# Recurrence levels with queries packed on their own partitions and a product for each head

**Profiler page.** The page is one execution under the profiler, slowest core; times in us unless marked ns, Lnnn a source line. Parts: engine busy times, 40 slices in busy tenths (PEclk is TensorE's granted clock), DMA queues, the critical chain, the costliest instruction groups (busy, mean ns, idle before and its releaser), DMA issues.

```text
span 4922.8 us, 75651 instructions
## 1 busy us (share of the span) xinstructions
PE 4554.2 (93%) x25798; PEld 3849.4 (78%) x25798; DVE 3128.6 (64%) x6247; ACT 1531.6 (31%) x2757; POOL 1842.4 (37%) x1918
## 2 busy tenths in 40 slices
PE   8889899999999986999999977899999978999997
PEld 6659778999989975666666665788899977888886
DVE  2664554767558866666666647545575775777777
ACT  2233441444422334000000033333253454233232
POOL 1110220000157767777776301022000045776742
PEclk9999999999999999999999997899999999999999
DMA  4331122656659982999999832212464734999997
GB/s 161 103 119 53 39 69 105 199 194 208 203 196 399 392 312 77 386 388 388 397 401 399 311 116 70 77 59 67 146 218 166 227 129 138 361 359 354 362 358 261
DMA packets 316700, 1103.74 MB, mean 224 GB/s; under 512 B 59393, under 2 KB 108673, under 8 KB 267873
## 3 DMA queue, kind: packets, MB, share of 16 engines
q1 hardware_dynamic: 165024, 648.09, 37.1%
q0 software_dynamic: 151488, 453.35, 24.6%
HBM read 1037.13 MB, written 62.03 MB: 223 GB/s over the span
## 4 chain that ended last, share of the span: by engine, by line
PE 74%; DVE 7%; POOL 6%; issue 5%; ACT 3%; DMA 3%; POOLq 1%; ACTq 0%; DVEq 0%; PEldq 0%; SPq 0%
PE PS L1352 18%; PE PS L1277 16%; PE PS L1361 9%; PE PS L1376 7%; PE PS L1222 6%; POOL arena L671 4%; PE PS L939 3%; PE PS L937 3%; PE PS L1180 3%; DMA arena<-in_experts,arena 2%; PE PS L1019 2%; PE PS L1259 2%; PE PS L998 1%; POOL arena L677 1%; PE PS L1076 1%
## 5 line engine op out<-in xcount | busy, mean ns | idle before, releaser
L671 POOL DMA_INDIRECT arena<-hx,arena x768 | 822.9, 1072 | 603.9 <-POOLq L406 332.3
L1277 PE MATMUL PS<-hS,wS 128*128 128x256 f32 x7680 | 960.6, 286 | 33.1 <-ACT wS L1677 20.8
L1277 PEld LDWEIGHTS PS<-hS,wS 128*128 128x128 f32 x7680 | 940.6, 193 | 43.6 <-issue 18.6
L1352 PE MATMUL PS<-hS,ring 128*128 128x256 f32 x4096 | 927.5, 380 | 12.7 <-POOLq L406 12.7
L1352 PEld LDWEIGHTS PS<-hS,ring 128*128 128x128 f32 x4096 | 778.8, 190 | 176.5 <-issue 60.3
L2471 DVE SCALAR_TENSOR_TENSOR PS<-arena,PS 128x1024 f32<-128x1024 f32 x462 | 593.5, 1285 | 109.4 <-DMA arena<-in_experts,arena 95.1
L677 POOL DMA_INDIRECT arena<-in_experts,arena x465 | 466.0, 1002 | 328.5 <-DVE PS L2471 217.7
L2501 DVE TENSOR_TENSOR wS<-ring,wS 128x1024 fp32r<-128x1024 f32 x320 | 391.6, 1224 | 290.3 <-ACT wS L1677 235.5
L2471 DVE SCALAR_TENSOR_TENSOR PS<-spare,arena,PS 128x1024 f32<-128x1024 f32 x300 | 386.1, 1287 | 139.1 <-DMA spare<-in_experts,arena 125.2
L1361 PE MATMUL PS<-ring,arena 128*128 128x512 f32 x1024 | 460.3, 592 | 0.1
L1795 ACT ACTIVATE arena<-PS 128x256 f32<-128x256 f32 x256 | 98.3, 384 | 1135.0 <-PE PS L1352 1128.4
(11 more groups left out here) (331 smaller groups left out, 6438.1 us busy)
## 6 DMA issues: line engine op xcount, KB each, us to landing
ring<-in_experts SPq DMA_DIRECT2D x256, 1024.0 KB, 7.8
ring<-in_experts SPq DMA_DIRECT2D x384, 512.0 KB, 5.0
ring<-in_wcat SPq DMA_DIRECT2D x80, 1024.0 KB, 4.8
hx<-arena SPq DMA_DIRECT2D x384, 128.0 KB, 3.5
ring<-in_wq SPq DMA_DIRECT2D x40, 1024.0 KB, 4.8
arena<-in_rpb POOLq DMA_DIRECT2D x96, 128.0 KB, 2.6
arena<-hx,arena POOLq DMA_INDIRECT x768, 6.6
arena<-xs POOLq DMA_DIRECT2D x20, 512.0 KB, 8.2
```

Of the source, the lines that this page charges most:

```text
L671: pool.indirect_dma_start(out=aX[n][:, k:k + 1], out_offset=None, in_=src, in_offset=bass.IndirectOffsetOnAxis(ap=at[:, k:k + 1], axis=0)) ...
L1277: mm = pe.matmul(bank[6 + c % 2][:, 0:PASS], u[:, k, :], hS[:, h, k, :], start=(part == 0 and k == 0), stop=(part == 2 and k == KD - 1))
L1352: mm = pe.matmul(bank[c % 2][:, 0:PASS], u[:, k, :], hS[:, 0, k, :].bitcast(F32), start=(k == 0), stop=(k == KD - 1))
```

**Old kernel.**

| | before |
|---|---|
| median of 3 | 4923.08 us (4918.48 to 4925.34) |
| profiled execution | 4924.49 us, span 4922.8 us |
| TensorE matmul busy | 4554.2 us (93%) |
| VectorE busy | 3128.6 us (64%) |
| ScalarE busy | 1531.6 us (31%) |
| GpSimd busy | 1842.4 us (37%) |
| mean granted TensorE clock | 0.971 |
| from one level's query products to the next's, layer 0 | 3.32 us (start at 229.03 and 232.35 us) |
| the same, layer 1 | 2.45 us (start at 3062.50 and 3064.95 us) |

**Computes.**

```python
def gla_chunk_scan(q, k, v, log_f, s0):
    """S_t = diag(f_t) S_{t-1} + k_t v_t^T, o_t = S_t^T q_t, chunkwise. q,k,log_f [B,L,H,dk]; v [B,L,H,dv]; s0 [B,H,dk,dv]."""
    ...
    def step(S, inp):
        qc, kc, vc, gc = inp
        b = jnp.cumsum(gc, axis=2)
        b_last = b[:, :, -1:, :]
        decay = jnp.exp(jnp.where(tri, b[:, :, :, None, :] - b[:, :, None, :, :], -jnp.inf))
        scores = jnp.einsum('bhtd,bhsd,bhtsd->bhts', qc, kc, decay)
        o = jnp.einsum('bhts,bhse->bhte', scores, vc) + jnp.einsum('bhtd,bhde->bhte', qc * jnp.exp(b), S)
        S = jnp.exp(b_last)[:, :, 0, :, None] * S + jnp.einsum('bhsd,bhse->bhde', kc * jnp.exp(b_last - b), vc)
        return S, o
```

**Change tried.**

`ops` writes the queries of both heads with one operation, each head on its own 64 partitions, into 64 columns a block. The tile needs no zeros any more. TensorE then multiplies each head by itself over 64 partitions, all blocks of head 0 first, into one PSUM bank for each head, and `merge` reads from there.

```diff
--- before.py
+++ after.py
@@ -223,7 +223,7 @@
         Bx = view(W + 5 * TOK, NB, P + 1)
         W2 = W + 5 * TOK + NB * (P + 1)
         Dl = [view(W2 + i * TOK, TOK) for i in range(2)]
-        Qt = [view(W2 + (2 + i) * TOK, TOK) for i in range(2)]
+        Qt = [view(W2 + (2 + i) * TOK, NB * 64) for i in range(2)]
         Kt = [view(W2 + (4 + i) * TOK, TOK) for i in range(2)]
         Asc = view(W2 + 6 * TOK, 2, NB, P)
         Qh, Kh, KhT = (view(W2 + (8 + i) * TOK, TOK) for i in range(3))
@@ -1097,9 +1097,12 @@
                             if lv >= 1:
 
                                 pe.wait_ge(s["lv_used"], n_(LEVELS + 1, max(1, lv - 1)))
-                            for c in range(fb, NB):
-                                mm = pe.matmul(PS[lv % 3][:, c * P:(c + 1) * P], Kt[lv % 2][:, c * P:(c + 1) * P],
-                                               Qt[lv % 2][:, c * P:(c + 1) * P], start=True, stop=True)
+                            for e in range(2):
+                                own = slice(64 * e, 64 * e + 64)
+                                for c in range(fb, NB):
+                                    mm = pe.matmul(bank[2 * (lv % 3) + e][:, c * 64:(c + 1) * 64],
+                                                   Kt[lv % 2][own, c * P:(c + 1) * P], Qt[lv % 2][own, c * 64:(c + 1) * 64],
+                                                   start=True, stop=True)
                             mm.then_inc(s["lv_pe"], 1)
                             if each == 6 and lv in (1, 3):
                                 late_tile(2 + lv // 2)
@@ -2171,7 +2174,6 @@
                 dve.wait_ge(s["layer_in"], 128 * (l + 1))
                 dve.memset(Bx[:, :, 0:1], 0.0)
                 for i in range(2):
-                    dve.memset(Qt[i], 0.0)
                     last = dve.memset(Kt[i], 0.0)
                 link(last)
                 at0 = fb * P
@@ -2251,11 +2253,8 @@
                                 dve.wait_ge(s["hg_k"], n_(1, 1))
                             qs, ks = (1, 0) if dr == 0 else (0, 1)
                             E = lv_halves(chunks3(Dl[lv % 2])[:, fb:], lv)
-                            qh = Qt[lv % 2].rearrange("p (c e b h) -> p c e b h", c=NB, e=2, h=1 << lv)[:, fb:]
-                            ql = lv_halves(chunks3(q_s)[:, fb:], lv)[qs]
-                            for e in range(2):
-                                own = slice(64 * e, 64 * e + 64)
-                                dve.tensor_tensor(qh[own, :, e], E[qs][own], ql[own], ALU.mult)
+                            qh = Qt[lv % 2].rearrange("p (c b h) -> p c b h", c=NB, h=1 << lv)[:, fb:]
+                            dve.tensor_tensor(qh, E[qs], lv_halves(chunks3(q_s)[:, fb:], lv)[qs], ALU.mult)
                             dve.tensor_tensor(lv_halves(chunks3(Kt[lv % 2])[:, fb:], lv)[ks], E[ks],
                                               lv_halves(chunks3(k_s)[:, fb:], lv)[ks], ALU.mult).then_inc(s["lv_ops"], 1)
 
@@ -2273,8 +2272,8 @@
                                     dst = lv_halves(Asc[:, e, fb:], lv)[1 - dr]
                                     mk = lv_halves(masks[:, dr, lv:lv + 1, :], lv)[1 - dr].broadcast_to(
                                         [P, nb, P >> (lv + 1), 1 << lv])
-                                    src = PS[lv % 3][:, 0:TOK].rearrange(
-                                        "p (c e b h) -> p c e b h", c=NB, e=2, h=1 << lv)[:, fb:, e]
+                                    src = bank[2 * (lv % 3) + e][:, fb * 64:NB * 64].rearrange(
+                                        "p (c b h) -> p c b h", c=nb, h=1 << lv)
                                 else:
                                     dst = Asc[:, e, fb:]
                                     mk = masks[:, dr, LEVELS, :].unsqueeze(1).broadcast_to([P, nb, P])
```

**Outcome.** Slower: a run takes 1.0% more time than it did.

| | before | after |
|---|---|---|
| median (6 runs each) | 4924.44 us (4918.48 to 4929.66) | 4975.97 us (4972.05 to 4978.73) |
| ratio | | 1.0104, 95% interval 1.0091 to 1.0117 |
| span of the profiled execution | 4922.8 us | 4969.6 us |
| recurrence of layer 0 | 201.1 us (165.5 to 366.6) | 247.0 us (162.1 to 409.1) |
| recurrence of layer 1 | 182.9 us (2950.2 to 3133.1) | 195.4 us (2987.4 to 3182.8) |

The change makes the kernel 1% slower, 51.5 us. The last two rows go from the first clearing of the score tile to the last pass's final group of products; both were read off the traces. Layer 0 loses 45.9 us and layer 1 12.5 us. The rest of the span differs by under 12 us the other way.

The account below looks back on a forecast made before the run. VectorE was taken as the path in the recurrence, with TensorE's runs limiting what arrives: 6.4 us in layer 0, 11 in layer 1, with cleared tiles about 19 us off 4924.44, so 4904 us, range 4895 to 4917.

Parts of the forecast that it names:

- VectorE's saving: Recurrence: one query product replacing two takes 29.7 us off VectorE; 6.4 us arrive in layer 0, 11 in layer 1.
- the cleared tiles: Recurrence: four tile clearings go, an estimated 2.2 us if each costs a product's 0.56 us, mostly on the path.
- The step that failed: Recurrence, TensorE: twice the products with half the rows and columns take unchanged time; 24 took 1.56 us, 12 took 1.60.
- The way to slower that was named: Recurrence, layer 1: each pass in one half keeps 0.13 us or 0.26; about 49 us more, about 4970 us; chance 0.05.

**Why the prediction was wrong.**

The main cause: the level products, split by head into 64 rows by 64 columns and issued one head after the other, became the work that VectorE waits for, both through their length in one half of the partitions and through a lower clock. Putting the heads in alternation, with nothing else altered, brought the kernel from 51.5 us above the one before to 5.5 us above it; so 46 us of the loss hang on that order. VectorE's part of the change alone, with the wide products kept and the scores of one head left out, made the kernel 24.1 us faster. The changed kernel with alternated heads stays 29.6 us above that one.

**VectorE's saving.** The prediction counted 29.7 us off VectorE's work and let 17.4 us of it arrive (6.4 in layer 0, 11 in layer 1), and about 19 with the cleared tiles. VectorE's part alone, in which the tiles are still cleared, gave 24.1 us. The mechanism was right, and the term was some 7 us low. The clearest difference is the clock of layer 1's recurrence, 0.84 instead of 0.77, with 128-row products that follow each other more closely; that it accounts for the 7 us is not shown. The clearing of the four tiles took 0.70 us each in the kernel before, against the estimated 0.56, and no run tested it alone.

**The step that failed.** It was "I take the products as unchanged in length", from a row in which 24 products of 64 by 64 took 1.56 us. That row alternated between the halves. The prediction noted the difference and gave it no time in its sum. These lengths for one level of 6 blocks were measured, and these times from one start to the next, read from the single starts in the traces:

| products of a level | at 2.4 GHz | at 1.2 GHz | start to start |
|---|---|---|---|
| 12 of 128 rows x 128 columns (before) | 1.46 to 1.60 us | 2.93 us | 0.112 and 0.213 us |
| 24 of 64 x 64, one half after the other (after) | 2.18 us | 4.06 us | 0.112 and 0.213 us; half of it at the turns |
| 24 of 64 x 64, halves alternated | 1.45 us | 2.78 us | two in 0.112 and in 0.213 us |
| 24 of 128 x 64 | 2.77 us | 5.25 us | 0.112 and 0.213 us |

The changed order needed 2.18 us for a level instead of 1.60, and 4.06 instead of 2.93 at the lower clock. So in these runs half the rows and half the columns made a product no shorter. Twice as many products cost twice the time unless two of them, in different halves, run at once; alternation gives that throughout, and the changed order only around each turn from one half to the other. By the Trainium skill, "TensorE: Matmul & The Clock Gate", section "Why this matters for your kernels", matmuls in distinct row groups run concurrently, which these numbers bear out. It also says there that a single matmul over 32 rows takes as long as one over 128; for 64 rows the traces agree, with 0.112 us from start to start at 64 and at 128 rows.

**The clock, which the prediction left out.** Over the recurrence of layer 0 the granted clock was 0.91 before, 0.79 after, 0.83 with alternated heads and 0.94 with VectorE's part alone; in layer 1 it was 0.77, 0.71, 0.73 and 0.84. The prediction kept the clock of before in every term. Alternated 64-row products are no longer than the 128-row ones at either level and VectorE does almost the same work, yet that kernel stays 29.6 us above VectorE's part alone; the clock is the difference that the traces show. One form of it is the modulation tiles. The 16 tiles between and behind the levels took 3.62 us each in the kernel before and with VectorE's part alone; with alternated heads they took 21.6 us more in all, and in the changed kernel 29.2 us more. No run forced the clock by itself. The rows of the array in use had a part in it: in layer 0 the clock fell in the last three levels, or at the tile behind them, in all four passes with 64-row products, in either order, and in none with 128-row ones, also when nothing but the rows was changed. TensorE was not idle when this happened: with 64 rows, a run of 72 products fell from 2.4 to 1.2 GHz without a gap, and one of 112 ran for 17 us at 1.2 GHz. The Trainium skill, same page, section "Part 1: The HAM clock gate", has the clock follow how busy TensorE has been; if busy means that products are in progress, these runs should have been at 2.4 GHz, and the traces contradict it.

**The way to slower that was named.** It said that each product keeps its 0.13 us (0.26 at the lower clock) and put about 49 us in layer 1, for 4970 us. The time came within 6 us of the measured 4976, but that is luck in the number: it put the loss in the wrong layer. Within one half the step was 0.112 us (0.213 at the lower clock), and with the overlap at the turns a level of layer 1 took 2.44 us (17.06 / 7) where 4.2 were forecast, no more than the 2.45 us of before. The recurrence of layer 1 lost only 12.5 us and that of layer 0 45.9. Layer 0 has six blocks and two modulation tiles between its levels; its level products, with these tiles, took about 32 us a pass instead of 22, with TensorE at work nearly all the time, so longer products and slower tiles add up in one line. It had 5 in 100; with the order known to differ from the row and the clock at 1.2 GHz in much of layer 1, it deserved more.

**What stayed open.** Widening the changed products to 128 rows brought the time to 5009.92 us: in layer 0 the clock then held where 64 rows let it fall, and in layer 1 it stayed at 1.2 GHz through 24 us of products. What keeps the clock low in layer 1 is open. Of the 29.6 us, the 21.6 us of slower tiles are the largest piece that the traces show, as an estimate, since the tile behind the last level is not wholly on the path. Putting two query operations back into the changed kernel cost 17.6 us, about two thirds of the 28 us that half a microsecond in each of 56 levels makes, so most of VectorE's saving arrived in the changed kernel too; it was outweighed.

**What to carry to other kernels.**

When a matmul over all partitions is split into two over halves, issue the halves in alternation, and take a duration only from a row in the same order as the new code. Count instructions too: a product over half the rows and half the columns was no cheaper here than a whole one. Then read what the granted clock was around such products: busy time without gaps is no proof of 2.4 GHz, and a fall is paid again by whatever TensorE does next. Widening a product with zeros can be the cheaper form: here VectorE's part with the wide products was the fastest of all, though that run leaves out one head's scores and is a bound, not a kernel to use.

**What the runs showed of the hardware.**

- The f32 product instructions start 0.112 us apart at 2.4 GHz and 0.213 us at 1.2 GHz, whether they have 128 rows by 128 columns, 128 by 64 or 64 by 64 within one half of the partitions. Alternated between the halves, two start in that time.
- With 64-row products the clock fell from 2.4 to 1.2 GHz while TensorE worked without a gap (0.90 in the first 4.6 us of one run, 0.50 in the next 4.5), and 17 us of them at 1.2 GHz did not see it rise.
- 128 x 64 products held 2.4 GHz for 8.22 us in each of four passes, but where they began at 1.2 GHz they stayed there for 24.15 us. 128 x 128 products in close succession that began at 1.2 GHz saw 2.4 GHz within their first or third level in each of four passes (24 of them took 5.93 us in one).
- A query product on 128 partitions costs VectorE what one on 64 does: 0.52 us where two on 64 took 1.14 us, at 384 elements each.
